# One hybrid decoder layer on eight cores: the mixer's engines in a new order, PSUM banks in two sets, and the decay matrix from sums split into three bf16 parts

## The diff under test

- The decay matrix: once for a tile TensorE computes the cumulative sums of dt*A, and ln(dt) minus those sums, transposed; VectorE splits both into three bf16 parts that add up to the float32 value. For every chunk of a unit, `seg` then adds three things in a bank with bf16 matmuls: a mask of -1e30, ln(dt_j) minus the sum at j, and the sum at i. ScalarE's Exp of it holds the mask and dt too. So `rhsp` on GpSimd, the masked copy `cbs` and the product of x with dt on VectorE are gone; `wt` reads C.B from PSUM.
- x goes out of PSUM by a ScalarE copy, and the product with the decay to the chunk's end moves from VectorE to GpSimd.
- `eb` uses the same bf16 parts in place of a float32 matmul, and ScalarE applies Exp where it copied before.
- Projections and the preparation of the next tile take PSUM banks 0 to 2, all else in the mixer banks 3 to 7. `WK` and `XDT` have two buffers.
- All four engines' loops for the prompt have a new order, over units n to n-4. The next tile's norm is in three passes: its squares in one, `xnb` in the next, the transposes in the one after. The loads of the weight ring follow the new order. For the sample the order stays nearly as it was.

The core of the diff, with TensorE's new loop in full and the start of ScalarE's; the loops of VectorE and GpSimd are rewritten in the same manner and left out here:

```diff
-    def take(self, use, ev, *step):
-        b = self.i % len(self.t)
-        self.i += 1
+    def take(self, use, among, ev, *step):
+        n = self.i.get(among, 0)
+        self.i[among] = n + 1
+        b = among[n % len(among)]
         before = self.drain[b]
...
+    ALL, PRJ, OTH = tuple(range(8)), (0, 1, 2), (3, 4, 5, 6, 7)
...
+        bk = bank(("psm", ti, 2), RME, ti, "n", among=PRJ)
+        te.wait_ge(*LNE.at(ti))
+        for s in range(NS):
+            h.matmul(bk[:, s * 128:s * 128 + P], B.LNR[0:P, s, :], ID[0:P, 0:P], start=True, stop=False)
+            ins = h.matmul(bk[:, s * 128:s * 128 + P], B.DTAR[0:P, s, :], NT[0:P, 0:P], start=False, stop=True)
+        ins.then_inc(*PSM.up(ti, 2))
...
         def seg(U, s):
-            bk = bank(("psg", U, s), LTE, U, s)
-            te.wait_ge(*RHE.at(U, s))
-            h.matmul(bk[0:P, 0:4 * P], SA_[0:P, 0:P], B.RHSP[(U * NS + s) % 4][0:P].rearrange("p a b -> p (a b)"), start=True, stop=True).then_inc(*PSG.up(U, s))
+
+            ti, n = U // 8, U % 8
+            bk = bank(("psg", U, s), LTE, U, s, among=OTH)
+            te.wait_ge(*CSE.at(ti, "n"))
+            cum, neg = B.CUM[ti % 2], B.NEG[ti % 2]
+            c = slice(s * 128, s * 128 + P)
+            h.matmul(bk[0:P, 0:4 * P], IDB[0:P, 0:P], NM[0:P, 0:P].unsqueeze(1).broadcast_to([P, 4, P]), start=True, stop=False)
+            h.matmul(bk[0:P, 0:4 * P], neg[0:96, c], SELH[0:96, 4 * n:4 * n + 4].unsqueeze(2).broadcast_to([96, 4, P]), start=False, stop=False)
+            for hd in range(4):
+                ins = h.matmul(bk[0:P, hd * P:(hd + 1) * P], SELH[0:96, 4 * n + hd:4 * n + hd + 1].broadcast_to([96, P]), cum[0:96, c], start=False, stop=hd == 3)
+            ins.then_inc(*PSG.up(U, s))
...
         def eb(U, hc):
             c = 2 * (U % 8) + hc
             ti = U // 8
-            q, m = c % 4, c // 4
-            bk = bank(("peb", U, hc), EBE, U, hc)
-            te.wait_ge(*EXE.at(ti))
-            h.matmul(bk[:, 0:T_], CONST[32 * q:32 * q + 32, C_SEL + m * 128:C_SEL + (m + 1) * 128], B.EXT[ti % 2][32 * q:32 * q + 32, 0:T_],
-                     start=True, stop=True).then_inc(*PEB.up(U, hc))
...
+            bk = bank(("peb", U, hc), EBE, U, hc, among=OTH)
+            te.wait_ge(*CSE.at(ti, "n"))
+            if nseq == 1:
+                te.wait_ge(*SELE.at(0))
+                ins = h.matmul(bk[:, 0:T_], SELB[0:96, 2 * c:2 * c + 2, :].rearrange("p a b -> p (a b)"), B.CUM[ti % 2][0:96, 0:T_], start=True, stop=True)
...
+        pe_dt(tiles[0])
+        pe_small(tiles[0])
+        for n in range(lo, hi + 4):
+            m = n - 1
+            if on(n - 4):
+                eb(n - 4, 1)
+            if on(n - 1):
+                p_x(n - 1, 3)
+            if sq_chunk(m - 2):
+                pe_tr(*sq_chunk(m - 2))
+            if m in DT_AT:
+                pe_dt(tiles[DT_AT[m]])
+            if on(n - 1):
+                p_x(n - 1, 0)
+            if on(n - 3):
+                states(n - 3, 1)
+            if on(n - 2):
+                b_trans(n - 2)
+                x_trans(n - 2)
+            if on(n - 1):
+                p_x(n - 1, 1)
+                p_rg(n - 1)
+            if on(n - 3):
+                y_diag(n - 3, 1)
+            if on(n - 1):
+                p_gg(n - 1)
+            if on(n - 2):
+                seg(n - 2, 0)
+            if on(n - 3):
+                eb(n - 3, 0)
+            if on(n - 2):
+                seg(n - 2, 1)
+                c_b(n - 2)
+                seg(n - 2, 2)
+                seg(n - 2, 3)
+            if on(n - 1):
+                p_z(n - 1, 1)
+                p_z(n - 1, 0)
+            if on(n - 3):
+                y_diag(n - 3, 0)
+            if on(n - 1):
+                gate(n - 1, 1)
+                gate(n - 1, 0)
+            if m in SMALL_AT:
+                pe_small(tiles[SMALL_AT[m]])
+            if on(n - 3):
+                y_off(n - 3, 1)
+            if on(n):
+                p_x(n, 2)
+            if on(n - 4):
+                norm(n - 4)
+            if on(n - 2):
+                states(n - 2, 0)
+            if on(n - 3):
+                y_off(n - 3, 0)
...
+        def x_copy(U):
+            ae.wait_ge(*PXT.at(U))
+            if U >= lo + 2:
+                ae.wait_ge(*PYD.at(U - 2, 0))
+                ae.wait_ge(*PYD.at(U - 2, 1))
+                ae.wait_ge(*XDDE.at(U - 2))
+            h.activation(out=B.XDT[U % 2][0:P].rearrange("p s c -> p (s c)"), in_=BK.of("pxt", U)[:].bitcast(BF16)[0:P, 0:NS * 256], func=AF.Copy).then_inc(*XDE.up(U))
...
-            h.activation(out=B.EBS[hc][:, :], in_=BK.of("peb", U, hc)[:, 0:T_], func=AF.Copy).then_inc(*EBE.up(U, hc))
-
...
+        for n in range(lo, hi + 4):
+            m = n - 1
+            if on(n - 2):
+                mult_ln(n - 2)
+                mult_exp(n - 2)
+                x_copy(n - 2)
+            if sq_chunk(m - 2):
+                act_xnt(*sq_chunk(m - 2))
+            if on(n - 1):
+                evict(n - 1, 4)
+            if on(n - 2):
+                lt(n - 2, 0)
+                lt(n - 2, 1)
+            if on(n - 3):
+                ebs(n - 3, 0)
+            if on(n - 2):
+                aexp(n - 2)
+                lt(n - 2, 2)
+                lt(n - 2, 3)
+            if on(n - 1):
+                gelu(n - 1)
...
+        for m, nm, out, rest in ((1, "c", B.CUM[ti % 2], B.RC), (2, "n", B.NEG[ti % 2], B.RN)):
+            ps = BK.of("psm", ti, m)
+            ve.wait_ge(*PSM.at(ti, m))
+            if 2 <= ti < 4:
+                ve.wait_ge(*PSG.at(8 * ti - 9, 3))
+                ve.wait_ge(*PEB.at(8 * ti - 9, 1))
+            h.tensor_copy(out[0:96, 0:T_], ps[0:96, 0:T_]).then_inc(*HIE.up(ti, nm))
+            ve.wait_ge(*HIE.at(ti, nm))
+            if ti > 0:
+                ve.wait_ge(*CSE.at(ti - 1, nm))
+            h.tensor_tensor(out=rest[0:96, 0:T_], in0=ps[0:96, 0:T_], in1=out[0:96, 0:T_], op=ALU.subtract).then_inc(*RME.up(ti, nm))
+            ve.wait_ge(*RME.at(ti, nm))
+            h.tensor_copy(out[32:64, 0:T_], rest[32:64, 0:T_]).then_inc(*SPL.up(ti, nm, 0))
+            h.tensor_copy(out[64:96, 0:T_], rest[64:96, 0:T_]).then_inc(*SPL.up(ti, nm, 1))
+            ve.wait_ge(*SPL.at(ti, nm, 1))
+            h.tensor_tensor(out=rest[64:96, 0:T_], in0=rest[64:96, 0:T_], in1=out[64:96, 0:T_], op=ALU.subtract).then_inc(*SPL.up(ti, nm, 2))
+            ve.wait_ge(*SPL.at(ti, nm, 2))
+            h.tensor_copy(out[64:96, 0:T_], rest[64:96, 0:T_]).then_inc(*CSE.up(ti, nm))
...
-        def x_rows(U):
-            pb = BK.of("pxt", U)[:].bitcast(BF16)
-            x4 = pb[0:P, 0:NS * 256].rearrange("p (s h d) -> p s h d", s=NS, h=4)
-            ti, n = U // 8, U % 8
...
-            h.tensor_tensor(out=B.XDT[0:P].rearrange("p s (h d) -> p s h d", h=4), in0=x4,
-                            in1=bc(B.DT[ti % 2][0:P, :, 4 * n:4 * n + 4].unsqueeze(3), [P, NS, 4, 64]), op=ALU.mult).then_inc(*XDE.up(U))
...
-            h.tensor_tensor(out=B.XDD[0:P].rearrange("p s (h d) -> p s h d", h=4), in0=x4,
-                            in1=bc(B.DD[ti % 2][0:P, :, 4 * n:4 * n + 4].unsqueeze(3), [P, NS, 4, 64]), op=ALU.mult).then_inc(*XDDE.up(U))
...
-            h.tensor_tensor(out=B.CBS[0:P], in0=BK.of("pcb", U)[0:P, 0:NS * 128].rearrange("p (s i) -> p s i", s=NS)[:, :, 0:P],
-                            in1=bc(TRI[0:P, 0:P].unsqueeze(1), [P, NS, P]), op=ALU.mult).then_inc(*CBE.up(U))
...
-            h.tensor_tensor(out=B.WT[s][0:P], in0=B.LT[(U * NS + s) % 2][0:P], in1=bc(B.CBS[0:P, s, :].unsqueeze(1), [P, 4, P]), op=ALU.mult).then_inc(*WTE.up(U, s))
...
+            h.tensor_tensor(out=B.WT[s][0:P], in0=B.LT[(U * NS + s) % 2][0:P], in1=bc(BK.of("pcb", U)[0:P, s * 128:s * 128 + P].unsqueeze(1), [P, 4, P]), op=ALU.mult).then_inc(*WTE.up(U, s))
...
-        def rhsp(U, s):
-            ti, n, q = U // 8, U % 8, U * NS + s
...
-            h.tensor_tensor(out=B.RHSP[q % 4][0:P], in0=bc(TRI[0:P, 0:P].unsqueeze(1), [P, 4, P]),
-                            in1=bc(B.DTA[ti % 2][0:P, s, 4 * n:4 * n + 4].unsqueeze(2), [P, 4, P]), op=ALU.mult).then_inc(*RHE.up(U, s))
+        def x_decay(U):
...
+            h.tensor_tensor(out=B.XDD[0:P].rearrange("p s (h d) -> p s h d", h=4), in0=B.XDT[U % 2][0:P].rearrange("p s (h d) -> p s h d", h=4),
+                            in1=bc(B.DD[ti % 2][0:P, :, 4 * n:4 * n + 4].unsqueeze(3), [P, NS, 4, 64]), op=ALU.mult).then_inc(*XDDE.up(U))
```

More of the change, by code:

```diff
@@ L51, with __init__ @@
 class Banks:
-    def __init__(self, nc, first, count, table):
-        self.t = [nc.alloc_psum_tensor("bank%d" % (first + i), [128, 512], F32) for i in range(count)]
+    def __init__(self, nc, count, table):
+        self.t = [nc.alloc_psum_tensor("bank%d" % i, [128, 512], F32) for i in range(count)]
         self.drain = [None] * count
-        self.i = 0
+        self.i = {}
         self.table = table
         self.here = {}
-    def take(self, use, ev, *step):
-        b = self.i % len(self.t)
-        self.i += 1
```

(281 more changed lines are left out.)

445 lines of the change are left out of this document (209 added, 236 removed).

## The program it belongs to

```python
def ssd_scan(x, dt, A, B, C, h0):          # chunks of 128 positions
    acs = jnp.cumsum(dt * A.reshape(G, R), axis=2)
    seg = acs[:, :, :, None] - acs[:, :, None, :]
    lmat = jnp.exp(jnp.where(mask, seg, -jnp.inf))
    cb = jnp.einsum('bcign,bcjgn->bcijg', C, B)
    w = cb[..., None] * lmat * dt[:, :, None]
    y_diag = jnp.einsum('bcijgr,bcjgrp->bcigrp', w, x)
    decay = jnp.exp(acs[:, :, -1:] - acs)
    chunk_states = jnp.einsum('bcjgn,bcjgr,bcjgrp->bcgrpn', B, decay * dt, x)
    ...
    y_off = jnp.einsum('bcign,bcgrpn->bcigrp', C, s_in) * jnp.exp(acs)[..., None]

def mixer(u, ...):
    proj = u @ p['w_in']                   # rg_x, rg_g, z, xbc, dt_raw, g_rg, g_ssd
    rg_xc, _ = causal_conv(rg_x, ...)      # 4 taps, then the RG-LRU gates and scan
    y_rg = h * jax.nn.gelu(rg_g)
    xbc_c = jax.nn.silu(causal_conv(xbc, ...))
    y, _ = ssd_scan(xh, dt, A, B, C, ssd_h0)
    y = (y + p['ssd_d'][:, None] * xh) * jax.nn.silu(z)
    ...                                    # grouped RMSNorm, two output projections, a gated merge

def layer(x, ...):                         # D_MODEL 1024, D_FF 2816, 32 heads of 64 in 8 groups
    x = x + 0.5 * rmsnorm(swiglu(rmsnorm(x, ...)))
    x = x + rmsnorm(mixer(rmsnorm(x, ...)))
    x = x + 0.5 * rmsnorm(swiglu(rmsnorm(x, ...)))
```

## Baseline

| what | value |
|---|---|
| median of three runs | 3249.36 us (3242.34 to 3388.23) |
| profiled execution | 3252.84 us, span 3251.8 us |
| spans of the eight cores | 3222.4 to 3251.8 us |
| busy: PE, DVE, ACT, POOL | 2400.8, 1386.3, 1321.6, 869.5 us |
| first FFN | about 0 to 550 us |
| prompt mixer (32 units) | about 550 to 1950 us |
| sample mixer (8 units) | about 2050 to 2400 us |
| merge and second FFN | about 2400 us to the end |

### One profiled run, no edit

How to read it: one execution, slowest core, us unless ns; L and a number is a source line. 1 busy time by engine, 2 the same in 40 slices (tenths; PEclk the granted TensorE clock), 3 DMA queues, 4 the chain that set the end, 5 groups by cost and what they waited for, 6 DMA issues and landing times.

```text
span 3251.8 us, 41920 instructions; the slowest of 8 cores (3222.4 to 3251.8 us)
## 1 busy us (share of the span) xinstructions
PE 2400.8 (74%) x12794; PEld 1174.2 (36%) x12981; DVE 1386.3 (43%) x2016; ACT 1321.6 (41%) x2493; POOL 869.5 (27%) x917
## 2 busy tenths in 40 slices
PE   1999999767666666667666652555599984999998
PEld 0444445323322222223222221434244442444444
DVE  0222222566666666666666670333133331222222
ACT  1223222566655665566556552535122222223222
POOL 0000000255555555555455561354200000000000
PEclk9999999867878888788888875665699996999999
DMA  9634544534534333333322217465632218012011
GB/s 184 116 92 121 87 101 95 159 85 89 111 81 101 95 95 94 80 95 89 88 74 70 73 33 213 136 200 150 202 121 89 88 52 285 27 52 78 27 42 46
DMA packets 108426, 334.51 MB, mean 103 GB/s; under 512 B 16690, under 2 KB 54330, under 8 KB 90877
## 3 DMA queue, kind: packets, MB, share of 16 engines
q1 hardware_dynamic: 101232, 264.05, 25.0%
q0 software_dynamic: 6976, 67.77, 13.4%
HBM read 334.14 MB, written 108.92 MB: 136 GB/s over the span
## 4 chain that ended last, share of the span: by engine, by line
PE 56%; issue 11%; DVE 11%; ACT 9%; DMA 7%; POOL 5%; SPq 1%; DVEq 0%; ACTq 0%; POOLq 0%
PE bank L506 11%; PE bank L453 10%; PE bank L441 10%; PE bank L445 9%; PE bank L672 9%; DVE xc L1231 3%; DVE wt L1264 2%; POOL s L1443 2%; POOL rhsp L1434 2%; PE bank L679 1%; ACT L969 1%; DMA t_xa<-xd 1%; DMA t_nwa<-nv 1%; ACT xf L896 1%; ACT L896 1%
## 5 line engine op out<-in xcount | busy, mean ns | idle before, releaser
L1231 DVE SCALAR_TENSOR_TENSOR xc<-wk,t_const,xc 128x512 f32<-128x512 f32 (+1 forms) x480 | 368.9, 823 | 52.4 <-ACT xc L880 52.0
L441 PE MATMUL bank<-t_xnt,wgu 128*128 128x512 bf16 (+1 forms) x1729 | 359.3, 349 | 23.6 <-ACT t_xnt L789 11.5
L445 PE MATMUL bank<-t_xnt,wgu 128*128 128x512 bf16 (+1 forms) x1729 | 352.8, 345 | 1.9 <-issue 0.2
L506 PE MATMUL bank<-t_xnt,ring 128*128 128x512 bf16 (+1 forms) x1514 | 307.0, 369 | 63.5 <-DMA ring<-scm 42.7
L1168 DVE TENSOR_TENSOR ht<-sg,bank 128x512 bf16<-128x512 f32 x176 | 120.9, 688 | 511.0 <-PE bank L445 474.5
L453 PE MATMUL bank<-wd,ht 128*128 128x512 bf16 x1382 | 304.6, 379 | 1.6 <-issue 0.3
L832 ACT ACTIVATE sg<-bank 128x512 f32<-128x512 f32 (+1 forms) x182 | 108.4, 596 | 475.8 <-PE bank L441 472.2
L506 PE MATMUL bank<-xnt,ring 128*128 128x512 bf16 x1007 | 269.9, 431 | 12.5 <-DVE sst L1277 10.3
L413 PE MATMUL bank<-t_idb,t_xnb 128*128 128x128 bf16 (+1 forms) x408 | 39.6, 256 | 271.7 <-DVE t_xnb L1125 271.7
L441 PEld LDWEIGHTS bank<-t_xnt,wgu 128*128 128x128 bf16 x1760 | 153.0, 99 | 193.8 <-issue 34.6
L506 PEld LDWEIGHTS bank<-t_xnt,ring 128*128 128x128 bf16 x1536 | 139.3, 116 | 213.2 <-issue 143.0
(11 more groups left out here) (183 smaller groups left out, 3601.6 us busy)
## 6 DMA issues: line engine op xcount, KB each, us to landing
ring<-scm SPq DMA_DIRECT2D x80, 1024.0 KB, 6.5
scm<-wmix POOLq DMA_DIRECT2D x26, 1024.0 KB, 9.9
t_xa<-xd SPq DMA_DIRECT2D x32, 512.0 KB, 7.6
o_sss<-s SPq DMA_DIRECT2D x16, 1024.0 KB, 7.4
y<-yd SPq DMA_DIRECT2D x4, 3072.0 KB, 12.6
wgu<-wgu POOLq DMA_DIRECT2D x11, 1024.0 KB, 22.5
scg<-wgu POOLq DMA_DIRECT2D x11, 1024.0 KB, 10.6
wgu<-scg SPq DMA_DIRECT2D x11, 1024.0 KB, 16.2
```

The costliest lines, as they stand in the source:

```text
L441: ins = h.matmul(bg[:, col:col + T_], F.WGU[j][:, o:o + 128], XNT[:, k, 0:T_], start=k == 0, stop=k == 7)
L445: ins = h.matmul(bu[:, col:col + T_], F.WGU[j][:, o:o + 128], XNT[:, k, 0:T_], start=k == 0, stop=k == 7)
L506: ins = h.matmul(bk[:, 0:T_], slot(r)[:, o:o + 128], xn[:, k, 0:T_], start=k == 0, stop=k == 7)
L1231: h.scalar_tensor_tensor(out=xc, in0=B.WK[:, j, (3 - k) * sh:(3 - k) * sh + T_], scalar=PF[:, w:w + 1], in1=xc, op0=ALU.mult, op1=ALU.add) ...
```

## A guess before measuring

The prediction took order and latency between in-order engines to bound the prompt mixer. Saving 10 us in each of 32 units, 320 us, less some 30 us for fill, drain and first preparation, gave 2,960 us, range 2,850 to 3,130.

## Measured

The kernel now needs 1.7% more time.

The changed kernel takes 3300.24 us (median, 3297.05 to 3303.36): 1.017 times the kernel before, with a 95% interval of 1.015 to 1.019. It is slower by 1.7%, clear of the noise and inside the margin of 2%, where 2,960 us was forecast. The ratios here are of fast executions alone, so one like the 3388.23 us of the kernel before, with the cores of one die at a lower granted clock, is left out. The profiled execution of the slowest core spans 3302.3 us.

The account below looks back on a forecast made before the run.

Parts of the forecast that it names:

- That no engine limits the prompt mixer, and order and latency do: Prompt mixer, about 1,400 of 3,250 us: a unit takes about 42 us, of which the busiest engine works 28.
- That the waits for the next tile's `xnb` would go: Prompt mixer: preparation spread over three passes nearly removes TensorE's largest wait, 63.6 us in five waits within 400 us.
- The step that failed: Prompt mixer: older units' work runs during the new unit's chains; perfect order gives 27 us a unit, with handovers 32.
- The rival named: Prompt mixer: three projection banks lock TensorE to ScalarE's order; 44 us a unit, kernel 3,340 us; chance of slower 0.03.
- The work per unit: Prompt mixer, busy time per unit after the change: PE near 24, DVE 25, ACT 27, POOL 19 us; ACT busiest.
- 32 us a unit: Prompt mixer: forecast time of a unit after the change, 10 us less for each of 32 units, 320 us.
- The sample stays about the same: Outside the prompt mixer: FFN, merge and the sample were forecast to take about the same time as before.
- the longer preparation that was forecast: First tile of the prompt: its longer preparation, together with a longer pipeline's fill and drain, costs some 30 us.

Follow-up runs that it names:

- all three edits: The changed kernel with the store of the normed output one step later, the transposes' bank from the set of five, and two sets of `wt` buffers: 3017.02 us.

## Looking back

### Why the prediction was wrong

The main cause of the slower time is one wait, in the place that the new order gave it. `wt`, the decay weights, has one set of buffers, so VectorE may not write those of one unit until TensorE has finished `y_diag`, its product of `wt` with x, for the unit before; and TensorE now does the second half of it late in its pass, behind both z projections. Behind `wt` in VectorE's fixed order stand the RG-LRU taps, then GpSimd's cast `xcb` and TensorE's gate matmuls. So TensorE waited for itself around a loop of three engines: VectorE stood 177.2 us for `y_diag`, and the gates stood 194.6 us for `xcb` in the prompt mixer. With a second set of `wt` buffers, and the room and waits that this needs, the kernel took 3106.34 us, 194 us less than the changed kernel's 3300.24 and 4.2% less than before. In the kernel before, VectorE also waited for `y_diag` of the unit before in each pass (83.4 us in its trace from 600 to 1800 us). But there the RG-LRU taps stood ahead of that wait, and none of TensorE's waits is put down to `xcb`. The new order put the taps behind it.

That wait is the largest part, and not the only one that can turn the sign: with the store one step later and the transposes' bank moved, but one `wt` set, the kernel took 3197.59 us, 1.5% less than before.

- **That no engine limits the prompt mixer, and order and latency do: right.** All four engines were busy for 53 to 67% of the stretch from 1050 to 1450 us before, and for 43 to 62% after, in a slower kernel.
- **That the waits for the next tile's `xnb` would go: right about them, wrong about the pass.** The 160.2 us are gone. But the transposes of that tile moved into the set of three PSUM banks that the projections rotate through, and more projections waited there for a drain by ScalarE or VectorE: 180.7 us of TensorE's waits ended on drains of that set. Taking the transposes' bank from the other set gave 71 us back, or 54 us when `wt` had two sets.
- **The step that failed: that work of older units fills every engine's gaps, so that 5 us of handovers on top of the busiest engine's 27 us make a unit of 32 us.** Work of older units only fills gaps if its buffers are free as well, and no buffer or semaphore was followed around the pass. A unit took 45.1 us, in which TensorE was busy for 28.3 and idle for 16.7. The diff had three holders in view: the wait of `wt` for `y_diag` of the unit before (194 us of the kernel), the transposes in the set of three banks (54 to 71 us), and the normed output made one pass later, while the DMA queue stored it in the old step (32 us).
- **The queue was not thought of at all.** From 1050 to 1450 us SyncE's queue waited 377.3 us for the normed output, with the loads of the weight ring behind it. With the store one step later, TensorE's waits for weights fell from 91.8 to 4.4 us and the kernel from 3300.24 to 3268.21 us.
- **The rival named was half right, and its number was near by luck.** It was that three banks tied to ScalarE's order lock the engines, with 44 us a unit and 3,340 us. A unit took 45.1 us, but only the transposes' share in these banks was tested, and it was worth 54 to 71 us, where the `wt` wait was worth 194 to 197 us. Three banks for the projections stayed in every run.
- **The work per unit: POOL and ACT near, PE and DVE too low.** From the first to the last cast, a unit of the changed kernel costs PE 28.3, DVE 26.7, ACT 26.1 and POOL 19.9 us; forecast were 24, 25, 27 and 19. So TensorE and not ScalarE is the busiest. Its work did shrink at the full clock: two chunks of `seg` take 1.3 us where they took 1.7, and `eb` takes 0.4 us a unit where it took 1.1. That makes some 1.5 us a unit, where 2 to 3 were forecast. The lower clock outweighs it: the granted clock was 0.79, and 0.82 before, when a unit cost PE 27.2 us. The last three units of the prompt, with the same matmul records, cost PE 27.8 us each at 0.79 in the changed kernel, and 25.5 at 0.89 with the later store and two `wt` sets.
- **32 us a unit was reached only at the end.** With the later store and two sets of `wt` the last three units of the prompt take 32.0 us each, but the mean of all is 37.7 us, and 35.9 us with all three edits. The passes that prepare a tile were not taken apart. The 3017.02 us of all three edits lie near the forecast partly by luck: 185 us come from the prompt mixer, where 320 were forecast, and 60 us from behind it, where none were.
- **"The sample stays about the same" was wrong in the good direction.** From the last prompt unit to the end 65.4 us were saved. The casts of the sample's eight units span 202.6 us (2098.2 to 2300.8) where they spanned 245.6 (1988.2 to 2233.8), which is 43.0 of them. Which part of the change did that was not taken apart.

The first unit's cast starts 15.3 us later, and 7 to 13 us later in the experiments. That is in line with the longer preparation that was forecast.

### What to carry to other kernels

When a loop over several in-order engines is reordered, list for every shared buffer who writes it next and who reads it last, and in which pass; a buffer whose last reader moved late in the pass needs a second copy, before any gain from the order is counted. Do the same for PSUM banks in a small rotation, where one more user shifts all the others, and for the DMA queue, which is one more in-order engine: whatever is produced one pass later must be stored one step later. Busy time per pass bounds the time from below only; the forecast has to come from the longest closed path through the engines.

### What the runs showed of the hardware

A stall cost more than its length, for TensorE's granted clock. Four stretches of the changed kernel, a wait and what follows it (us, then busy time and count of PE, PEld, DVE, ACT and POOL, granted clock, DMA share, GB/s):

```profile
1214.30:1220.90 6.60, 0.15 (x1) 0.00 (x1) 6.49 (x9) 4.03 (x7) 6.60 (x6) 0.87 0.59 180
1220.90:1224.40 3.50, 3.47 (x8) 1.02 (x8) 0.62 (x1) 0.00 (x0) 3.38 (x3) 0.50 0.00 0
1224.50:1226.90 2.40, 2.40 (x15) 1.13 (x16) 1.35 (x2) 1.27 (x2) 0.00 (x0) 0.67 0.00 0
1227.00:1234.00 7.00, 7.00 (x51) 3.70 (x51) 0.00 (x0) 2.38 (x4) 0.00 (x0) 1.00 0.01 2
```

TensorE was idle for 6.5 us, and the projection after it ran at 0.50 of full speed (the 1.2 GHz level): eight matmuls in 3.57 us, where a projection at 1.00 (2.4 GHz) takes 1.74 us. So this wait added about 1.8 us to its own length, and by an estimate some 0.8 us more in the 2.4 us at 0.67. After the gates' wait of 6.3 us that ends at 1840.99 us the clock is at 0.50 too. The Trainium skill says the same in "TensorE: Matmul & The Clock Gate", section "What's actually happening": "the default state is throttled, and activity releases the throttle." The trace agrees.

The same cast on GpSimd took 611 ns before (32 times, 611 to 617) and 1,406 ns after. In the place looked at before, VectorE ran a product beside it that reads one operand from PSUM. After, it runs the scan, with both tensors in SBUF; and in the first unit, beside taps of `xc` with both tensors in SBUF, the cast took 992 ns. The normed output on VectorE (`yst`) went from 740 to 1,251 ns in the mean (1050 to 1450 us); in one place after, GpSimd's product of two float32 SBUF tensors runs beside it. By that a new order also sets which instructions meet, but no run changed only this, so the cause is not shown by itself. The Trainium skill's "GPSIMD Engine Reference", section "8. Key points", has it that GpSimd shares its SBUF interfaces with VectorE and contends with instructions that have two SBUF inputs. The trace agrees for the cast beside the scan.
